# A transformer block on eight cores: the branch sum, the experts' stores and the final sum are rewritten

**Profile.** How to read it: one execution, slowest core, us unless ns; L and a number is a source line. 1 busy time by engine, 2 the same in 40 slices (tenths; PEclk the granted TensorE clock), 3 DMA queues, 4 the chain that set the end, 5 groups by cost and what they waited for, 6 DMA issues and landing times. The chain is left out here.

```text
span 4114.7 us, 69548 instructions; the slowest of 8 cores (4042.3 to 4114.7 us)
## 1 busy us (share of the span) xinstructions
PE 2879.7 (70%) x23860; PEld 1821.3 (44%) x23860; DVE 1351.8 (33%) x3175; ACT 1854.1 (45%) x2358; POOL 1100.5 (27%) x1083
## 2 busy tenths in 40 slices
PE   2288888888885788888888876666627788877400
PEld 0144444444443677777777744333313344443200
DVE  0155555555553111011111124344372222222366
ACT  0044434444442899999999951111112222222222
POOL 1133323333331000000000013333324544455354
PEclk8599989999998899999999987777758999999755
DMA  8622222222224877687767533333337866556687
GB/s 153 120 81 94 80 91 81 86 88 86 87 81 104 135 127 118 108 132 122 119 117 116 104 106 133 135 125 133 113 126 246 288 218 224 191 192 223 223 281 265
DMA packets 277554, 581.31 MB, mean 141 GB/s; under 512 B 169266, under 2 KB 178242, under 8 KB 258498
## 3 DMA queue, kind: packets, MB, share of 16 engines
q0 software_dynamic: 82208, 334.74, 35.3%
q1 hardware_dynamic: 181186, 191.78, 14.9%
q10 hardware_dynamic: 13824, 50.34, 3.7%
HBM read 747.71 MB, written 249.56 MB: 242 GB/s over the span
## 5 line engine op out<-in xcount | busy, mean ns | idle before, releaser
L815 ACT ACTIVATE pTt<-pS 128x1024 bf16<-128x1024 f32 (+1 forms) x1088 | 995.1, 1225 | 76.0 <-PE pS L786 75.0
L786 PE MATMUL pS<-qta,kta 96*128 96x256 bf16 (+1 forms) x4352 | 682.8, 281 | 107.8 <-DMA vsb<-V_d 33.8
L438 PE MATMUL pP<-win,hT 128*128 128x512 bf16 x2816 | 672.2, 392 | 39.9 <-ACT hT L509 23.4
L805 PE MATMUL pO<-vsb,pTt 128*128 128x65 bf16 x8576 | 469.5, 197 | 84.7 <-issue 76.9
L805 PEld LDWEIGHTS pO<-vsb,pTt 128*128 128x128 bf16 x8576 | 426.0, 100 | 120.3 <-issue 86.5
L786 PEld LDWEIGHTS pS<-qta,kta 96*128 96x128 bf16 x4352 | 362.5, 100 | 221.0 <-issue 176.6
L438 PEld LDWEIGHTS pP<-win,hT 128*128 128x128 bf16 x2816 | 275.1, 102 | 360.2 <-issue 91.4
L825 DVE TENSOR_TENSOR pTt<-pTt,tri_bf 128x256 bf16<-128x256 bf16 x128 | 37.3, 291 | 811.5 <-ACT pTt L815 810.8
L1402 PE MATMUL pG<-wg,xT 128*128 128x512 bf16 x768 | 201.2, 409 | 98.4 <-ACT xT L1427 90.1
L952 ACT CAST h2b<-h 128x1024 bf16<-128x1024 f32 x32 | 33.5, 1046 | 451.8 <-POOL h L1045 451.8
L1427 ACT COPY xT<-pX 128x1024 bf16<-128x1024 bf16 x96 | 97.2, 1012 | 309.5 <-remote 241.1
(11 more groups left out here) (233 smaller groups left out, 4240.1 us busy)
## 6 DMA issues: line engine op xcount, KB each, us to landing
Y_d<-ysb SPq DMA_DIRECT2D x96, 512.0 KB
WB_d<-w_gate POOLq DMA_DIRECT2D x32, 1024.0 KB
WB_d<-w_up POOLq DMA_DIRECT2D x32, 1024.0 KB
WB_d<-w_down POOLq DMA_DIRECT2D x32, 1024.0 KB
xt<-x_oth POOLq DMA_DIRECT2D x32, 512.0 KB
xt<-x_own POOLq DMA_DIRECT2D x32, 512.0 KB
GB_d<-sgb SPq DMA_DIRECT2D x32, 512.0 KB
GA_d<-GAt SPq DMA_DIRECT2D x32, 512.0 KB
```

The lines of the kernel that those rows point to most:

```text
L438: ins = pe.matmul(pP[u % 3][:, :], lhsT=hT[j][:, kc, :], rhs=win[:, kc, COL[s]:COL[s] + 512], start=(kc == 0), stop=(kc == 7))
L786: ins = pe.matmul(pS[s][:, a * 256:(a + 1) * 256 - q0], lhsT=K[:, kt * 128:(kt + 1) * 128], rhs=qs[:, q0:256], start=True, stop=True)
L805: ins = pe.matmul(O[:, q * 65:q * 65 + 65], lhsT=pTt[s][:, c0:c0 + 128], rhs=V[:, 4 * g + a, :], start=(g == 0 and a == 0 and q == 0), sto ...
L815: act.activation(out=pTt[m % 4][:, 0:w], in_=pS[m % 3][:, 0:w], func=AF.Exp).then_inc(*pT_set.one())
```

**Old kernel.**

- time, median of 3 runs: 4133.98 us (4125.1 to 4139.3)
- the profiled execution: 4116.23 us; span 4114.7 us on the slowest core, 4042.3 on the fastest
- TensorE busy: 2879.7 us (70%)
- ScalarE busy: 1854.1 us (45%)
- VectorE busy: 1351.8 us (33%)
- GpSimd busy: 1100.5 us (27%)
- granted TensorE clock, mean: 0.861 of full speed
- moved by transfers: 581.31 MB, mean 141 GB/s

**Computes.**

```python
h = rmsnorm(x, norm1_g) * (1 + sc1) + sh1
p_a, q, k, v, gate_a, gate_b = split(h @ w_in)
y_a = spatial_gating_mixer(p_a, ...) @ w_branch_a
y_b = moba_attention(q, k, v) @ w_branch_b
merged = sigmoid(gate_a) * y_a + sigmoid(gate_b) * y_b
x = x + g1 * (merged @ w_out)
h = rmsnorm(x, norm2_g) * (1 + sc2) + sh2
# router: one of 4 groups, 2 of its 8 experts; 32 experts with 1024 -> 512 -> 1024
# per choice: y = (silu(h @ w_gate[e]) * (h @ w_up[e])) @ w_down[e], times the router's weight
x = x + g2 * hierarchical_moe(h, ...)
return rmsnorm(x, final_norm_g)
```

**Change tried.**

- Branch sum: g1 is multiplied into `w_out` during attention, on VectorE. VectorE adds x to the product straight from PSUM and so writes x1. TensorE turns x1 in place of h2 and multiplies it by router weights that carry the norm's gain; VectorE then scales the logits by each row's rstd and adds the constant part, computed once. GpSimd adds the shift and writes the bfloat16 copy. ScalarE takes the squares. Loads go out from SyncE into three buffers each; PSUM for products has three banks.
- Experts: gate and up weights lie side by side and come in one transfer. The router's 32 weights are stored behind each row of h2; a one-hot row picks the slot's. VectorE multiplies both halves of the output by that weight and by g2, and GpSimd writes each row with an indirect transfer to the place of its token and choice; unused rows go to spare places.
- Final sum: three plain loads per tile, six deep, two additions, then the norm.

```diff
+                    kc = u - 12
+                    if 0 <= kc < 8:
+                        if kc >= 2:
+                            pool.wait_ge(*wo_set(kc - 1))
+                        pool.dma_start(out=wof[kc % 2][:], in_=w_out[kc * 128:(kc + 1) * 128, :]).then_inc(*wof_here[kc % 2].ld())
...
+                    kc = (oc - 20) // 2
+                    if oc % 2 == 0 and 0 <= kc < 8:
+                        dve.wait_ge(*wof_here[kc % 2].at(kc // 2 + 1))
+                        dve.tensor_tensor(out=wo[:, kc, :], in0=wof[kc % 2][:], in1=GT1, op=ALU.mult).then_inc(*wo_set.one())
@@ branch sum: loads (SyncE)
+                for k in range(-2, NOT + 4):
+                    if ok(k + 2):
+                        t = k + 2
+                        j = t % 3
+                        if t >= 3:
+                            sp.wait_ge(*mb_set(t - 2))
+                        sp.dma_start(out=gbt[j][:], in_=GB_d[t * 128:(t + 1) * 128, :]).then_inc(*g_here[j].ld())
+                        sp.dma_start(out=gat[j][:], in_=GA_d[t * 128:(t + 1) * 128, :]).then_inc(*g_here[j].ld())
+                        if t >= 3:
+                            sp.wait_ge(*x1_set(2 * (t - 2)))
+                        sp.dma_start(out=xt[j][:], in_=x_own[t * 128:(t + 1) * 128, :]).then_inc(*xt_here[j].ld())
...
@@ branch sum: squares (ScalarE)
+                        act.wait_ge(*x1_set(2 * t + 2))
...
+                        act.activation(out=junk_g[:], in_=x1[t % 3][:], func=AF.Square, accum_out=ss[:, t % 3, 0:1]).then_inc(*ssum.one())
@@ branch sum: turns and router (TensorE)
-                    if ok(k - 3):
-                        t = k - 3
-                        pe.wait_ge(*h2_set(t + 1))
+                    if ok(k - 2):
+                        t = k - 2
...
-                                ins = pe.transpose(out=pH[hh][:, kc * 128:(kc + 1) * 128], in_=h2[t % 2][:, (4 * hh + kc) * 128:(4 * hh + kc + 1) * 128], identity=ident_f[:])
-                            ins.then_inc(*(hTa_full if hh == 0 else hTb_full).one())
+                                ins = pe.transpose(out=pH[hh][:, kc * 128:(kc + 1) * 128], in_=x1[t % 3][:, (4 * hh + kc) * 128:(4 * hh + kc + 1) * 128], identity=ident_f[:])
+                            ins.then_inc(*(xTa_full if hh == 0 else xTb_full).one())
...
-                            pe.matmul(pL[:, 0:36], lhsT=h2T[:, kc, :], rhs=wr[:, kc, :], start=(kc == 0), stop=False)
-                        pe.matmul(pL[:, 0:36], lhsT=ones_f[0:1, :], rhs=br[0:1, :], start=False, stop=True).then_inc(*pL_full.one())
+                            ins = pe.matmul(pL[:, 0:36], lhsT=x1T[t % 2][:, kc, :], rhs=wrG[:, kc, :], start=(kc == 0), stop=(kc == 7))
+                        ins.then_inc(*pL_full.one())
@@ branch sum: GpSimd
+                for t in range(NOT):
+                    pool.wait_ge(*svar(t + 1))
+                    pool.tensor_tensor(out=ss[:, t % 3, 2:3], in0=ss[:, t % 3, 1:2], in1=half, op=ALU.pow).then_inc(*rstd.one())
+                    pool.wait_ge(*h2_set(t + 1))
+                    if t >= 2:
+                        pool.wait_ge(*h2_st[t % 2].at(t // 2))
+                    pool.tensor_tensor(out=h2b[t % 2][:], in0=h2[t % 2][:], in1=SH2, op=ALU.add).then_inc(*h2b_set.one())
-                        pool.tensor_tensor(out=x1[j][:], in0=t32b[:], in1=xt[j][:], op=ALU.add).then_inc(*x1_set.one())
...
-                        pool.tensor_tensor(out=h2[j][:], in0=t32c[:], in1=SH2, op=ALU.add).then_inc(*h2_set.one())
@@ branch sum: VectorE
+                        dve.scalar_tensor_tensor(out=lgall[:, t, :], in0=pL[:, 0:36], scalar=ss[:, t % 3, 2:3], in1=brow[:], op0=ALU.mult,
+                                                 op1=ALU.add).then_inc(*lg_set.one())
...
+                        dve.scalar_tensor_tensor(out=h2[t % 2][:], in0=x1[t % 3][:], scalar=ss[:, t % 3, 2:3], in1=G2, op0=ALU.mult, op1=ALU.mult).then_inc(*h2_set.one())
...
-                            dve.tensor_tensor(out=t32b[:, g * 512:(g + 1) * 512], in0=pP[u % 2][:, :], in1=GT1[:, g * 512:(g + 1) * 512], op=ALU.mult).then_inc(*t32b_set.one())
-                        dve.scalar_tensor_tensor(out=junk_g[:], in0=x1[j][:], scalar=1.0, in1=x1[j][:], op0=ALU.mult,
-                                                 op1=ALU.mult, accum_out=ss[:, 0:1]).then_inc(*ssum.one())
...
-                        dve.scalar_tensor_tensor(out=t32c[:], in0=x1[j][:], scalar=ss[:, 2:3], in1=G2, op0=ALU.mult, op1=ALU.mult).then_inc(*t32c_set.one())
+                            dve.tensor_tensor(out=x1[t % 3][:, g * 512:(g + 1) * 512], in0=pP[u % 3][:, :], in1=xt[t % 3][:, g * 512:(g + 1) * 512], op=ALU.add).then_inc(*x1_set.one())
@@ experts
-                    pool.indirect_dma_start(out=wg[i][:].rearrange("p a b -> p (a b)"), in_=wgv, out_offset=None, in_offset=wrow(s),
-                                            bounds_check=bc_reg, oob_is_err=False).then_inc(*w_here[i].ld())
-                    pool.indirect_dma_start(out=wu[i][:].rearrange("p a b -> p (a b)"), in_=wuv, out_offset=None, in_offset=wrow(s),
+                    pool.indirect_dma_start(out=wgu[i][:].rearrange("p a b -> p (a b)"), in_=wguv, out_offset=None, in_offset=wrow(s),
...
+                def put_y(s):
+                    b = blk(s)
+                    pool.wait_ge(*yb_set(s + 1))
+                    pool.indirect_dma_start(out=YS_d[:, :], out_offset=bass.IndirectOffsetOnAxis(ap=dst[:, b:b + 1], axis=0), in_=ysb[s % 4][:],
+                                            in_offset=None).then_inc(*y_st[s % 4].ld())
...
+                    put_y(s - NL)
...
-                    act.copy(out=ysb[s % 3][:, 0:512], in_=pY[0][:, :]).then_inc(*ya_set.one())
...
-                    dve.tensor_copy(out=ysb[s % 3][:, 512:1024], in_=pY[1][:, :]).then_inc(*yb_set.one())
...
+                    for cg in range(2):
+                        dve.wait_ge(*pY_full(2 * s + 1 + cg))
+                        dve.scalar_tensor_tensor(out=ysb[s % 4][:, cg * 512:(cg + 1) * 512], in0=pY[cg][:, :], scalar=ws[:, s % 4:s % 4 + 1],
+                                                 in1=GT2[:, cg * 512:(cg + 1) * 512], op0=ALU.mult, op1=ALU.mult).then_inc(*(ya_set if cg == 0 else yb_set).one())
...
+                    dve.scalar_tensor_tensor(out=wj[:], in0=xg[s % 4][:, 512:544], scalar=1.0, in1=eoh[:, blk(s), :], op0=ALU.mult,
+                                             op1=ALU.mult, accum_out=ws[:, s % 4:s % 4 + 1]).then_inc(*ws_set.one())
...
-                    sp.dma_start(out=Y_d[b * 128:(b + 1) * 128, :], in_=ysb[s % 3][:]).then_inc(*y_st[s % 3].ld())
+                sp.dma_start(out=H2_d[:, 512:544].rearrange("(t p) c -> p t c", p=128), in_=W_all[:]).then_inc(*wt_st.ld())
@@ final sum
+                for t in range(NOT):
+                    if t >= FB:
+                        sp.wait_ge(*ob_set(t - FB + 1))
+                    sp.dma_start(out=x1t[t % FB][:], in_=X1_d[t * 128:(t + 1) * 128, :]).then_inc(*x1_here[t % FB].ld())
+                    sp.dma_start(out=ylo[t % FB][:], in_=YS_d[0 + t * 128:0 + (t + 1) * 128, :]).then_inc(*ylo_here[t % FB].ld())
+                    sp.dma_start(out=yhi[t % FB][:], in_=YS_d[4096 + t * 128:4096 + (t + 1) * 128, :]).then_inc(*yhi_here[t % FB].ld())
...
-                    pool.indirect_dma_start(out=ylo[j][:], in_=Y_d[:, :], out_offset=None,
-                                            in_offset=bass.IndirectOffsetOnAxis(ap=idx_all[:, t, 0:1], axis=0)).then_inc(*ylo_here[j].ld())
...
+                        dve.wait_ge(*x1_here[j].at(r))
+                        dve.wait_ge(*ylo_here[j].at(r))
+                        dve.tensor_tensor(out=x1t[j][:], in0=x1t[j][:], in1=ylo[j][:], op=ALU.add).then_inc(*sum_a.one())
+                        dve.wait_ge(*sum_a(t + 1))
+                        dve.wait_ge(*yhi_here[j].at(r))
+                        dve.tensor_tensor(out=x1t[j][:], in0=x1t[j][:], in1=yhi[j][:], op=ALU.add).then_inc(*sum_b.one())
```

More of the change, by code:

```diff
@@ L111, in build @@
     GB_d = dscr("GB_d", [4096, 1024], F32)
+    MOD2_d = dscr("MOD2_d", [16, 128], F32)
     X1_d = dscr("X1_d", [4096, 1024], F32)
-    H2_d = dscr("H2_d", [4096, 1024], BF16)
-    Y_d = dscr("Y_d", [96 * 128, 1024], F32)
-    WB_d = [dscr("WB%d_d" % i, [8192, 4096], BF16) for i in range(3)]
+    YS_d = dscr("YS_d", [20480, 1024], F32)
+    H2_d = dscr("H2_d", [4096, 544], F32)
+    WGU_d = dscr("WGU_d", [8192, 8192], BF16)
+    WD_d = dscr("WD_d", [8192, 4096], BF16)
     gs = ExitStack()
@@ L762, in att_sp @@
                 load_first()
+                sp.dma_start(out=MOD2_d.rearrange("a p -> (a p)").unsqueeze(0), in_=mod[0:1, 3072:5120]).then_inc(*wc_sp.ld())
                 sp.dma_start(out=wr[:], in_=w_rt.rearrange("(kc p) f -> p kc f", p=128)).then_inc(*wc_sp.ld())
@@ L868, in build @@
             em = SB(ph, "em", [128, NOT, 32], F32)
-            eq1 = SB(ph, "eq1", [128, NOT, 32], F32)
-            csum = SB(ph, "csum", [128, NOT, 32], F32)
```

(128 more changed lines are left out.)

355 lines of the change are left out of this document (134 added, 221 removed).

**After the run.** Run time went down by 8.2%.

| | before | after |
|---|---|---|
| median | 4129.54 us (4 runs) | 3813.22 us (3780.13 to 3878.39, 4 runs) |
| profiled execution, slowest core | 4114.7 us | 3788.0 us |
| mean granted TensorE clock on that core | 0.861 | 0.874 |

The ratio is 0.9179 (95% interval 0.9086 to 0.9271), so the kernel is 8.2% faster. The forecast was 3890 us with a lower bound of 3840.

A forecast was written before the change was run, and what follows sets the result against it. The prediction took TensorE's own work to bound the branch sum once GpSimd's steps left its loop. It summed 4134 - 210 (branch sum) - 35 (final sum) = 3889, and predicted 3890 us, range 3840 to 3965.

The forecast's parts named there:

- The change removes both GpSimd steps from the loop.: Branch sum: TensorE's wait for GpSimd's shifted h (196.0 us) and GpSimd's for the gated product (307.9 us) leave the loop.
- At a clock near 0.9 its 11.8 us shrink to about 10; with some coupling I take 11.3 us a tile.: Branch sum: TensorE's own work bounds each token tile, 18.5 us before; some 380 us with the fill, 210 us less.
- Attention: I count nothing there.: Attention: eight more VectorE products cost nothing, because ScalarE bounds that stage.
- Experts: no change.: Experts: stays at 858 us; VectorE's extra 0.7 us a block is hidden, and GpSimd still issues four indirect transfers a block.
- Final sum: 35 us less.: Final sum: plain loads, six deep, replace two gathers and reach 323 GB/s, 6.5 us a tile instead of 7.7.
- The strongest way to the other side: Experts: output store queues behind weight loads, blocks go from 8.3 to some 11.3 us, adding 290 us; chance of slower 0.04.

**Why the prediction was wrong.**

The direction held and the place too: faster, and by the branch sum. The time did not: 3890 us was forecast with a lower bound of 3840, and 3813.22 was measured.

- **The main cause.** The kernel is 8% faster because a closed ring of waits was opened, and TensorE no longer stands in it. The stage that sums the branches and feeds the router fell from 593.4 to 285.2 us (mean of the cores), 308 of the 332 us that the cores gained. In the kernel before, the work of neighbouring tiles stood in one ring across three engines, here one lap of it on core 1 (start, duration):

```profile
2714.95 3.01 POOL L1035 TENSOR_TENSOR x<-t32b,xtc 128x1024 f32<-128x1024 f32 x1 [11.12 <-DVE t32b L1075]
...
2717.91 0.55 POOL L1040 TENSOR_TENSOR ssc<-ssc,misc 128x1 f32<-128x1 f32 x1
...
2718.63 1.28 DVE L1089 SCALAR_TENSOR_TENSOR t32c<-x,ssc,mod 128x1024 f32<-128x1024 f32 x1 [2.26 <-POOL ssc L1040]
...
2720.18 2.34 POOL L1045 TENSOR_TENSOR h<-t32c,mod 128x1024 f32<-128x1024 f32 x1 [1.72 <-DVE t32c L1089]
...
2722.77 1.94 PE L989 MATMUL pH<-ident_f,h 128*128 128x128 f32 x8 [6.13 <-POOL h L1045]
...
2725.09 3.16 PE L998 MATMUL pPc<-wbb,aT 128*128 128x512 bf16 x8 [0.38 <-ACT aT L934]
...
2728.09 3.62 PE L1007 MATMUL pPc<-wo,mT 128*128 128x512 bf16 x16
...
2731.81 0.69 DVE L1075 TENSOR_TENSOR t32b<-pPc,mod 128x512 f32<-128x512 f32 x1 [0.76 <-PE pPc L1007]
...
2732.83 3.00 POOL L1035 TENSOR_TENSOR x<-t32b,xtc 128x1024 f32<-128x1024 f32 x1 [10.31 <-DVE t32b L1075]
```

  GpSimd adds x for one tile and, by its program order, only then takes the power and the shift of the tile before; TensorE turns those shifted rows, and only then come its next two products; VectorE gates the second of them for GpSimd's next addition, 17.88 us after the first (2732.83 - 2714.95). TensorE idles 6.13 us of it. With the old order and the additions on GpSimd put into the new kernel, the stage took 561.3 us, one lap 17.07 us, and TensorE idled 5.8 us in each. In the new kernel it is busy 49.69 of 50 us.
- **"The change removes both GpSimd steps from the loop."** In the new kernel this held: TensorE's own work is the bound. What the steps are worth came out otherwise, and the prediction did not name VectorE's order of work, which the change also altered. With the router put back on the shifted rows and the new order kept, the stage took 294.3 us, 9 more. Moving, in that kernel, one tile's variance and scaling behind the next tile's sum brought it from 294.3 to 455.7 us. Adding x on GpSimd as well brought it to 561.3. In this sequence, of 308 us, 161 go with the order, 106 with GpSimd's addition inside it, 9 with the shift, and 32 with the rest, which was not taken apart (593.4 - 561.3: the separate gating, squares on VectorE, fewer buffers and banks). The shares belong to this sequence of edits: with the new order and the router on x1 kept, GpSimd's addition alone cost 52 us (336.9). The old order with the router on x1 was not run. TensorE would then wait for neither the scaling nor the shift, so turning x1 may by itself open the ring; that the new order is needed beside it is not shown. Squares on VectorE and two load buffers instead of three, put back alone, cost 6 us (291.3).
- **"At a clock near 0.9 its 11.8 us shrink to about 10; with some coupling I take 11.3 us a tile."** This term, TensorE's time for one tile of 128 tokens, was mis-sized, and it carries the miss. Measured were 285.2/32 = 8.9 us a tile. The clock did not stay near 0.9: in the new kernel it is 1.00, with TensorE busy 99 of 100 us. In this stage it was 0.76 in the kernel before, with TensorE busy 64 of 100 us, 0.92 with GpSimd's addition alone put back (91 of 100) and 0.88 with the router on the shifted rows and the old order (73 of 100). The rows of before held a stretch at 1.00 as well: the experts' stage, with TensorE busy 78.53 of 100 us. By the row of before alone, an estimate of 11.8 x 0.76 / 1.00 is 9.0 us. There was no coupling to add either, since TensorE ended up waiting for nothing. Forecast for the stage was 380 us, 95 too much.
- **"Attention: I count nothing there."** Missed: it took 29.8 us more. The eight products were harmless, as assumed. What cost time was the load of w_out placed in GpSimd's stream of weight conversions: GpSimd waited 101.2 us for VectorE to free a buffer, the conversions bunched up behind, the transfers of one head's V took 164 us to issue instead of 38 (core 2), and TensorE waited 18 to 36 us on the eight cores for the queries behind it. With w_out loaded once at the start, and the same products, V took 35 us again and attention 1081.3 us, against 1107.4 in the new kernel and 1077.6 before.
- **"Experts: no change."** Held in effect. Slot tables and experts together took 806.2 us and now 801.2 us. The row-by-row store did not stretch the blocks: cores 4 to 7 took 682 us in the experts' stage before and 684 after. The strongest way to the other side, that store stretching each of 96 blocks by 3 us, did not come about.
- **"Final sum: 35 us less."** Held: 247.2 to 206.1 us, 41 less, at 329 GB/s where 323 had been estimated. The Trainium skill ("DMA: Bandwidth & Descriptors", section "Specifications") gives a limit of about 358 GB/s per core for memory. Over these 100 us the measured rate stays under it; single stretches of 50 us in this stage lie above, up to 391 GB/s (core 5, from 3500 us). No run took the three plain loads, their depth and the shorter chain of additions apart, so which of them gave the 41 us is not shown.

In sum: branch sum 98 us more gain than forecast, final sum 6, experts and slot tables 5, the stages ahead of attention 8, attention 30 less: 87 us, and the mean of the cores moved by 332 us where 245 had been forecast (316 between the medians of the slowest core).

**What to carry to other kernels.**

When no engine of a pipelined stage is full, write down one lap of the ring: which instruction of tile k has to wait, by program order alone, behind one of tile k+1. Moving that instruction ahead can be worth more than making any of them faster: with the router on the shifted rows it was worth 161 of 455.7 us here. When the ring opens, cost TensorE at the clock that a full TensorE was granted, and not at the mean clock of a stage that starved it. And a small load should not be put into a queue that carries a steady stream if it has to wait for another engine there: the stream stalls, and comes back as a burst that other loads wait behind.

**What the runs showed of the hardware.**

- The granted clock made a small wait count twice. With the addition of x put back on GpSimd, TensorE waited 0.8 us a tile (22.0 us in 28 waits), but the stage grew by 52 us, 1.6 us a tile: TensorE's own work also ran at a granted clock of 0.92 instead of 1.00.
- GpSimd's additions of 128 x 1024 float32 from SBUF took different times in one kernel. In the kernel before, the shift took 2.34 us; the addition of x took 2978 ns on average, and 3.01 us in the lap above, with VectorE's squares (1.22 us, from 2714.54 us) still running at its start. With the squares on ScalarE and VectorE idle meanwhile, the addition of x took 2.49 us in two halves. The stage's first addition of x, before any squares, took 2.33 us; no run varies the squares alone. VectorE's addition of the same shape took 1226 ns. The Trainium skill ("GPSIMD Engine Reference", section "3.1 Elementwise — side-by-side cycle accounting") has GpSimd's add 1.96 times slower than VectorE's in its own measurement; the 2.34 us here are 1.9 times VectorE's time, which agrees, and the 2978 ns are 2.4 times.
- The experts' stage is longer on cores 0 to 3 than on cores 4 to 7 in every profiled execution: 751 against 682 us before, 730 against 684 after, 750 against 695 with w_out loaded early, though all eight run the same code on like amounts of work. No run here tells why, and the mean of cores 0 to 3 lies anywhere from 720 to 788 us in the kernels that share this stage's code.
